# Fewer weight-split slots between the top-k steps of a PEER layer

### What does this kernel compute?

```python
def peer_ffn(h, lw):
    def chunk(xc):
        q = (xc @ wq).reshape(PEER_CHUNK, PEER_HEADS, 2, PEER_HALF)
        s = jnp.einsum('thpd,hpnd->thpn', q, keys)
        s_top, i_top = lax.top_k(s, PEER_TOPK)                      # 16 of 128, two axes
        cand_s = (s_top[:, :, 0, :, None] + s_top[:, :, 1, None, :]).reshape(PEER_CHUNK, PEER_HEADS, n_cand)
        cand_i = (i_top[:, :, 0, :, None] * PEER_N_KEYS + i_top[:, :, 1, None, :]).reshape(PEER_CHUNK, PEER_HEADS, n_cand)
        best_s, best_pos = lax.top_k(cand_s, PEER_TOPK)             # 16 of 256
        eid = jnp.take_along_axis(cand_i, best_pos, axis=-1)
        w = jax.nn.softmax(best_s.astype(jnp.float32), axis=-1).astype(xc.dtype)
        act = jax.nn.gelu(jnp.einsum('thkd,td->thk', jnp.take(u_tab, eid, axis=0), xc), approximate=False)
        return jnp.einsum('thk,thkd->td', w * act, jnp.take(v_tab, eid, axis=0))
```

### What was edited?

The searches keep all their operations and their order. Between them fewer low parts are made: one in the middle of each group of four top-16 searches instead of two, none behind the reduction that ends the index lookup, and in `token_picks` one behind whole token tiles (tile 1 for all heads, tile 2 from head 3, all three from head 5) instead of one for each so many operations. The low parts left over follow the last head's picks. `TOPS_AT`, and with it the places of the exponentials on ScalarE, move to match.

```diff
-TOPS_AT = (17, 29, 41, 54, 68, 83, 98, 114)
+TOPS_AT = (13, 21, 30, 39, 49, 59, 70, 81)
...
-            def top16(src, rep, vals_, idx, before=None):
+            def top16(src, rep, vals_, idx, mid):
 
                 made = [pick(dve.max(v[:, 0:8], s)) for v, s in zip(vals_, src)]
                 for c, (m, v, s, r, x) in enumerate(zip(list(made), vals_, src, rep, idx)):
-                    if c == C // 2:
-                        next_lo()
                     picked(m)
                     dve.memset(held[:, c:c + 1], 0.0)
                     pick(dve.max_index(x[:, 0:8], v[:, 0:8], s))
                     made.append(pick(dve.match_replace(r, v[:, 0:8], s, -3.0e38)))
+                mid()
                 again = []
                 for m, v, r in zip(made[len(src):], vals_, rep):
                     picked(m)
                     again.append(pick(dve.max(v[:, 8:16], r)))
-                next_lo()
...
-                top16([scores[:, n, :] for n in rows_], s_rep, [v1[:, n, :] for n in rows_], [i1u[:, n, :] for n in rows_])
+                top16([scores[:, n, :] for n in rows_], s_rep, [v1[:, n, :] for n in rows_], [i1u[:, n, :] for n in rows_], next_lo)
...
-                top16([flat(v) for v in cand], cand_rep, [best[:, n, :] for n in rows_], [pos[:, t, :] for t in range(TT)])
+                top16([flat(v) for v in cand], cand_rep, [best[:, n, :] for n in rows_], [pos[:, t, :] for t in range(TT)], next_lo)
...
                 pick(dve.tensor_reduce(ij[:, :, h * HK:(h + 1) * HK], eq, AX.X, ALU.add))
-                next_lo()
                 w = best[:, h * TT:(h + 1) * TT, :]
...
-                spent = 0
-
-                def between():
-                    nonlocal spent
-                    spent += h
-                    if spent > 11:
-                        next_lo()
-                        spent = 0
...
                                            earlier(eid, t).unsqueeze(1).to_broadcast([P, TOPK, h, TOPK]), ALU.is_equal))
-                    between()
                     picked()
                     pick(dve.tensor_tensor(same, same, earlier(flat(best), t).unsqueeze(1).to_broadcast([P, TOPK, h, TOPK]), ALU.mult))
-                    between()
                     picked()
...
                     dve.wait_ge(pick_ready, h * DT + t + 1)
-                    between()
+                    if t == 1 or h >= 3 and t == 2 or h >= 5:
+                        next_lo()
```

More of the change, by code:

```diff
@@ L1835, in _ @@
                 pair_tops(h)
-                assert lo_n[0] == TOPS_AT[h], (h, lo_n[0])
+                assert lo_n[0] == TOPS_AT[h]
             token_picks(PH - 1)
```

### What did one profiled run look like?

The page is one execution under the profiler, slowest core; times in us unless marked ns, Lnnn a source line. Parts: engine busy times, 40 slices in busy tenths (PEclk is TensorE's granted clock), DMA queues, the critical chain, the costliest instruction groups (busy, mean ns, idle before and its releaser), DMA issues.

```text
span 2627.6 us, 34782 instructions
## 1 busy us (share of the span) xinstructions
PE 2519.6 (96%) x11864; PEld 2102.6 (80%) x11864; DVE 1702.0 (65%) x3123; ACT 928.6 (35%) x1297; POOL 735.9 (28%) x646
## 2 busy tenths in 40 slices
PE   7998999898999999999999999999999888999998
PEld 3886878676887888888788999999998656788786
DVE  4787768677566776677722587878787594444434
ACT  3222863623233333333333333333334264222222
POOL 0000000000027555556565366666640000000000
PEclk9999999999999999999999999999999999999999
DMA  5221913254234444444453799999994201222221
GB/s 231 93 79 58 365 47 122 95 185 174 82 115 134 144 144 144 144 144 144 132 209 132 244 352 342 351 347 350 341 354 143 72 1 56 87 97 96 88 96 64
DMA packets 177219, 433.56 MB, mean 165 GB/s; under 512 B 32752, under 2 KB 81904, under 8 KB 176752
## 3 DMA queue, kind: packets, MB, share of 16 engines
q1 hardware_dynamic: 123888, 331.61, 36.8%
q0 software_dynamic: 34816, 67.41, 7.3%
q10 hardware_dynamic: 18432, 33.56, 3.4%
HBM read 371.48 MB, written 61.01 MB: 165 GB/s over the span
## 4 chain that ended last, share of the span: by engine, by line
PE 84%; DVE 10%; ACT 2%; DMA 2%; issue 2%; SPq 0%; POOL 0%; ACTq 0%; DVEq 0%
PE ps L460 17%; PE ps L462 17%; PE ps L461 17%; PE ps L759 8%; PE ps L760 8%; PE ps L761 8%; PE ps L670 2%; PE ps L486 1%; DVE wlo L1296 1%; PE ps L654 1%; DMA ar<-mod 1%; DVE ar L1340 1%; PE ps L505 1%; DVE ar L1951 1%; DVE tiny L1955 1%
## 5 line engine op out<-in xcount | busy, mean ns | idle before, releaser
L1296 DVE TENSOR_TENSOR wlo<-raw,whi 128x1024 fp32r<-128x1024 f32 x426 | 521.4, 1224 | 605.8 <-ACT whi L882 604.5
L882 ACT ACTIVATE whi<-raw 128x1024 fp32r<-128x1024 f32 x426 | 451.0, 1059 | 689.2 <-PE ps L761 407.1
L2096 POOL DMA_INDIRECT w_scratch<-ar x384 | 406.5, 1059 | 1022.8 <-issue 852.9
L460 PE MATMUL ps<-b_hi,whi 128*128 128x512 f32 x1344 | 531.4, 395 | 18.6 <-DVE wlo L1296 9.8
L462 PE MATMUL ps<-b_hi,wlo 128*128 128x512 f32 x1344 | 525.9, 391 | 0.0
L461 PE MATMUL ps<-b_lo,whi 128*128 128x512 f32 x1344 | 525.7, 391 | 0.0
L759 PE MATMUL ps<-a_hi,whi 128*128 128x384 f32 x1024 | 345.7, 338 | 13.1 <-DVE a_lo L1856 13.1
L460 PE MATMUL ps<-a_hi,whi 128*128 128x512 f32 x832 | 335.9, 404 | 13.1 <-DVE wlo L1296 7.1
L761 PE MATMUL ps<-a_hi,wlo 128*128 128x384 f32 x1024 | 344.5, 336 | 0.0
L760 PE MATMUL ps<-a_lo,whi 128*128 128x384 f32 x1024 | 344.5, 336 | 0.0
L461 PE MATMUL ps<-a_lo,whi 128*128 128x512 f32 x832 | 326.6, 393 | 0.0
(11 more groups left out here) (249 smaller groups left out, 3033.8 us busy)
## 6 DMA issues: line engine op xcount, KB each, us to landing
raw<-panels SPq DMA_DIRECT2D x430, 512.0 KB, 3.4
gelu_scratch<-ar ACTq DMA_DIRECT2D x128, 256.0 KB, 2.1
w_scratch<-rstd SPq DMA_DIRECT2D x32, 768.0 KB, 11.1
ar<-w_scratch SPq DMA_DIRECT2D x128, 192.0 KB, 4.5
ar<-gelu_scratch SPq DMA_DIRECT2D x128, 192.0 KB, 5.3
ar<-mod SPq DMA_DIRECT2D x32, 512.0 KB, 5.3
ar<-panels SPq DMA_DIRECT2D x3, 2048.0 KB, 20.2
w_scratch<-ar POOLq DMA_INDIRECT x384
```

The lines of the kernel that those rows point to most:

```text
L460: pe.matmul(bank, w_h, hi[:, k, :], start=(k == 0), stop=False)
L882: act.activation(whi[:, u % SPLIT, :], raw[:, u % RAW, :], ACT.Copy).then_inc(hi_ready, 1)
L1296: dve.tensor_tensor(wlo[:, u % SPLIT, :], raw[:, u % RAW, :], f32(whi[:, u % SPLIT, :]), ALU.subtract).then_inc(lo_ready, 1)
L2096: nc.gpsimd.indirect_dma_start(experts, bass.IndirectOffsetOnAxis(offs[:, k:k + 1], 0), vals[:, k:k + 1], None)\
```

### What were the times without the change?

| | |
|---|---|
| time, median of 3 runs (lowest to highest) | 2629.41 us (2628.64 to 2632.63) |
| the profiled execution: its time, its span | 2629.41 us, 2627.6 us |
| busy TensorE, VectorE, ScalarE, GpSimd | 96%, 65%, 35%, 28% of the span |
| chain that ended last | TensorE 84%, VectorE 10%, ScalarE 2%, DMA 2% |
| the matmul at L460 waiting for the low part (L1296), 735 to 1460 us | 6.1 us in 5 waits, the longest 3.3 us |
| VectorE waiting for the high part (L882), 850 to 1650 us | 275.3 us in 130 waits |

### Did it help?

Slower: a run takes 0.62% more time than it did.

The changed kernel takes 2646.72 us (median, 2645.24 to 2647.91) against 2630.07 us for the kernel before: a ratio of 1.0062, 95% interval 1.0044 to 1.0080, or +16.6 us. The profiled execution took 2645.3 us, its span is 2643.5 us.

A forecast was written before the change was run, and what follows sets the result against it. TensorE was taken to bound the dense stage, one panel every 5.44 us. About 27 us of waits against 6.1, a few us for the clock and head 1's shorter stretch gave +21 us: 2650 us, 8 in 10 between 2636 and 2662.

The forecast's parts named there:

- How long TensorE can go on: Dense stage: TensorE needs a low part 2.05 us after its earliest end; VectorE may work 6.2 us once, 4.2 us long-run.
- The join of one head's search to the next: Index lookup into next head's search: 1.22 + 2.29 us and twelve operations make 6.9 us, 0.7 us over, seven times.
- Whole tiles in the comparison with earlier heads: token_picks, whole tiles of 5.5 us in head 6; by the same scaling heads 2 to 5 lose about 8 us together.
- head 6: token_picks(6): the first tile, with the opening work, runs over by about 1.2 us, the next two by 1.3 us each.
- The last head: Lookup and a whole tile of head 7 join into some 12 us, then two tiles of 6.2 us: about 10 us.
- The sum: Dense stage: about 27 us of waits against 6.1 before, a few us more for the clock, head 1 shorter: +21 us.
- A few microseconds for a lower clock: Dense stage: a few us more at a lower clock, on top of about 27 us of waits.
- the waits of the kernel before: Dense stage before the change: the low part is late only five times, 6.1 us in all.
- head 1's shorter stretch: Head 1's search: its long stretch gets shorter, counted toward +21 us without a size of its own.
- The way to the other side: VectorE's 275 us of waiting for high parts absorb the longer stretches: about 2620 us; faster by over 0.2% got 0.07.

### Why was the prediction right?

**The main cause.** The change leaves fewer places (slots) in VectorE's searches at which the low part of a weight panel is made. VectorE so works for up to 11.9 us between two low parts, while TensorE can go on for only about 6.2 us without one (its wait there was 5.72 us, and 11.90 − 5.72 = 6.18); TensorE waited for the low part 15 times in the dense stage, 16.7 us in all (5 times and 6.1 us before). With the searches ending at the same panel and VectorE equally busy, but low parts spaced by about 4 us of work and never more than 5.2 us, the dense stage lost nothing and the kernel took 2621.04 us, against 2641.80 us with the changed slots. In both of these runs the second, smaller cause was taken out, which was not forecast: table loads on ScalarE, about 3 us. "Lost" is here what the spacing of the Gelus, one for each panel, has over the undisturbed 5.44 us.

**How long TensorE can go on.** The prediction took from the timeline that a low part may come 2.05 us late, so that one stretch may hold 6.2 us of work. The join of one head's search to the next, 6.9 us by its estimate, was to lose 0.7 us, seven times with the last. The trace shows 6.64 us there (a low part ends at 983.89 us, the next starts at 990.53 us) and a wait of 0.46 us, so the limit of 6.2 us holds again (6.64 − 0.46 = 6.18). The Gelu intervals at these joins are 0.75 us too long, six times: 4.5 us. The limit was right. That 0.7 us came out as forecast is in part luck: the stretch was estimated 0.3 us too long, and each wait lost some 0.3 us beyond itself.

```profile
982.66 1.23 DVE L1296 TENSOR_TENSOR wlo<-raw,whi 128x1024 fp32r<-128x1024 f32 x1 [0.29 <-ACT whi L882]
983.80 1.22 DVE L1752 TENSOR_TENSOR ar<-ar 128x1024 f32<-128x1024 f32 x1
985.05 2.29 DVE L1756 TENSOR_REDUCE ar<-ar 128x128 f32<-128x2048 f32 x1
...
987.61 0.86 DVE L1695 MAX8 ar<-ar 128x8 f32<-128x128 f32 x4
...
990.53 1.21 DVE L1296 TENSOR_TENSOR wlo<-raw,whi 128x1024 fp32r<-128x1024 f32 x1
```

**Whole tiles in the comparison with earlier heads.** Forecast: about 8 us lost for heads 2 to 5 and 3.8 us for head 6. The intervals show 0.7, 1.4, 4.5 and 0.7 us for heads 2 to 5, 7.3 us in all, and 3.1 us for head 6. The sums are right in size. Where one late tile of head 6 followed another, 5.5 us of work against the 4.2 us that the long run allows, 1.3 us each were forecast, and the intervals show 1.28 and 1.27 us. Most of the 7.3 us falls on head 4, where two tiles stand between two low parts, 9.6 us of work.

**The last head.** Forecast: a stretch of about 12 us, then two of 6.2 us, some 10 us lost. Measured: 11.9 and twice 6.3 us, and with the table loads taken out a loss of 10.2 us, against 5.2 us before. Putting these slots alone into the kernel before raised its loss there from 5.2 to 10.2 us and its time from 2626.68 to 2631.34 us; giving the changed kernel the old slots there lowered the loss to 6.2 us. The cause is right, but the 10 us are made up otherwise than forecast, which is luck: 5.8 us and twice 2 us were the terms, and the three stretches lost 8.1, 0.0 and 2.1 us. Behind the long wait TensorE ran in part at its lower clock (0.70 granted from 1122 to 1130 us); that made the first loss larger and probably spared the second.

**The sum.** The single terms came to about 27 us, which the prediction called waits, and +21 us was forecast; +16.6 us was measured. As waits the sum was too high: the profile lists 16.7 us. As lost time it fits, with 24.9 us once the table loads are taken out. Between the two lie some 0.3 us with each of the 15 waits and, behind the two longest (2.7 and 5.7 us), matmuls at the lower clock. Two things were therefore mis-sized. A few microseconds for a lower clock were added on top, while the terms already held all that the stage lost. And from this the prediction subtracted the waits of the kernel before, 6.1 us, where that kernel had lost 11.3 us by the same measure; a credit for head 1's shorter stretch made up for part of that. Lost against lost gives 24.9 − 11.3 = 13.6 us for the slots. That the forecast of +21 us came as near as it did to the measured time owes something to the 3 us of the table loads, which it did not have.

**What was missed.** The remaining 3 us come from ScalarE. The earlier end of the searches moved the last softmax exponential to the panel just ahead of ScalarE's loop over the remaining Gelus, which starts at a multiple of four panels. In the kernel before three Gelus stood between them. Now each turn of the loop, four panels, loads tables twice, 1.28 us each: once ahead of a panel copy, once ahead of a Gelu. The late copy makes the low part late: TensorE's weight loads waited for it 15 times behind the searches, 4.4 us in all, and the Gelu intervals show 0.18 us lost in each of 15 turns, 2.7 us. With four Gelus put between the exponential and the loop, the loads fell from 23 to 8 at the Gelu and the loss from 27.9 to 24.9 us. The times alone, 2646.72 and 2641.80 us, do not separate the two kernels. The Trainium skill, ScalarE activation tables: per-element evaluation and per-set limits, section "Table sets in the compiler and the runtime", says that the compiler places the loads block by block; the trace agrees in so far as the loads stand inside the loop, 13 ahead of copies and 13 ahead of Gelus from 1150 to 1450 us. The Trainium skill, ScalarE: Activation LUTs, section "What ACT_TABLE_LOAD costs", puts a load at 1283 ns; each one in this trace took 1283 ns.

**The way to the other side.** The prediction named it: VectorE's idle time might absorb the longer stretches, at about 2620 us. For the changed slots it didn't. But the idle time was enough in sum: with evenly cut stretches the search ended as early, no wait was left, and the kernel took 2621.04 us. What decided was the length of each stretch, not the busy share.

### What carries over to other kernels?

When one engine serves another between its own work, judge each stretch between two services by itself: the longest that the buffers allow is the period plus the time that the service may come late, less the service, here a panel of 5.44 us, a low part that may be 2.05 us late and takes 1.23 us: 5.44 + 2.05 − 1.23 = 6.26 us once (the waits give 6.18 us), and 5.44 − 1.23 = 4.2 us in the long run. Place the services by the time of the work since the last one, not by its structure; here that removed all losses in the stage with VectorE as busy. Compare gains and losses in one measure, as the spacing of a regular event, because the listed waits leave out what the clock costs and what each restart costs, and look at table loads again whenever the order ahead of a loop has changed.

### What was not expected of the hardware?

A function table wanted by the work ahead of a loop set what was loaded in every turn of it: 13 loads of 1283 ns ahead of copies and 13 ahead of Gelus between 1150 and 1450 us, none there once Gelus stood ahead of the loop.

A wait of TensorE cost more than its length. At a granted clock of 1.00 the panels with waits of 0.46 us lost 0.75 us, with 0.98 us 1.27 us, and with 1.06 us 1.37 us: some 0.3 us beyond the wait each time.

A wait may or may not be followed by a lower clock. At the same place, near 835 us, the kernel before showed a window with 2.08 us of idle time, a clock of 0.97 and 205 matmuls, and the same code, in the kernel before with only its last head changed, 2.09 us, 1.00 and 212 matmuls; the panel there lost 3.98 and 2.38 us. The long wait at the last head was followed by matmuls 0.42 to 0.43 us apart, 0.22 to 0.23 us ahead of it, that is the lower and the higher of the two levels, 1.2 and 2.4 GHz.
